# The next layer's modulation sums four steps later in VectorE's order

**Trace summary.** One profiled execution on the slowest core, in us unless ns is written; L12 is line 12 of the kernel. 1 busy time (PEld: TensorE's weight loads), 2 busy tenths in 40 slices (PEclk: granted clock), 3 DMA queues, 4 the chain that ended last, 5 costly groups with the idle time before them and its releaser, 6 DMA issues.

```text
span 4089.8 us, 55724 instructions; the slowest of 8 cores (4033.5 to 4089.8 us)
## 1 busy us (share of the span) xinstructions
PE 3390.9 (83%) x20322; PEld 1616.7 (40%) x20322; DVE 1667.6 (41%) x2270; ACT 1405.2 (34%) x1976; POOL 75.6 (2%) x139
## 2 busy tenths in 40 slices
PE   4878885758987988889996888877579999999999
PEld 2444442324443433334443444433234444444444
DVE  4355554546332342333412344545454433343332
ACT  3544453642211211112113555555523223322221
POOL 0000000000000000000000000000000000000000
PEclk9988887868998999999997999988689999999999
DMA  7745569657655465565435633272286554455333
GB/s 208 191 113 125 107 120 157 103 129 221 158 142 138 124 163 132 122 164 124 120 94 143 184 75 83 70 154 64 79 216 167 134 129 118 114 134 133 104 93 83
DMA packets 666761, 535.06 MB, mean 131 GB/s; under 512 B 198656, under 2 KB 596096, under 8 KB 666496
## 3 DMA queue, kind: packets, MB, share of 16 engines
q1 hardware_dynamic: 613904, 460.68, 42.5%
q0 software_dynamic: 42352, 37.24, 7.3%
q10 hardware_dynamic: 10240, 33.56, 3.3%
HBM read 488.91 MB, written 102.79 MB: 145 GB/s over the span
## 4 chain that ended last, share of the span: by engine, by line
PE 64%; DMA 10%; DVE 8%; ACT 7%; issue 7%; SPq 4%; another core or an unknown queue 0%; DVEq 0%; ACTq 0%; POOL 0%; POOLq 0%
PE psall L1061 26%; PE psall L1075 15%; PE psall L764 7%; DMA stgF<-w_ada 5%; PE psall L771 4%; PE psall L1033 4%; ACT SX L1219 2%; ACT lnd L1243 2%; DMA stg<-w_ada 1%; SPq L623 1%; DVE mixo L1574 1%; PE psall L971 1%; DVE vst L1456 1%; ACT lnd L1245 1%; DVE actb L1626 1%
## 5 line engine op out<-in xcount | busy, mean ns | idle before, releaser
L1061 PE MATMUL psall<-hT,wis 128*128 128x512 bf16 x5632 | 1292.7, 389 | 128.0 <-DVE actb L1626 125.0
L1061 PEld LDWEIGHTS psall<-hT,wis 128*128 128x128 bf16 x5632 | 557.4, 100 | 827.2 <-issue 205.0
L1075 PE MATMUL psall<-wosb,actb 128*128 128x512 bf16 x2816 | 641.0, 388 | 46.8 <-DVE actb L1626 38.9
L1219 ACT ACTIVATE SX<-psall 128x1024 bf16<-128x1024 f32 (+2 forms) x456 | 426.7, 959 | 459.1 <-PE psall L898 134.5
L1303 ACT ACTIVATE sil<-psall 128x512 f32<-128x512 f32 x352 | 210.0, 597 | 1081.9 <-PE psall L1061 1079.3
L1626 DVE TENSOR_TENSOR actb<-psall,sil 128x512 bf16<-128x512 f32 x352 | 242.3, 690 | 627.6 <-ACT sil L1303 627.6
L1075 PEld LDWEIGHTS psall<-wosb,actb 128*128 128x128 bf16 x2816 | 277.5, 100 | 385.6 <-issue 82.7
L764 PE MATMUL psall<-hT,wqk 128*128 128x512 bf16 x1536 | 390.5, 412 | 22.4 <-ACT SX L1219 12.6
L1033 PE MATMUL psall<-wout_sb,mxs 128*128 128x512 bf16 x1024 | 248.8, 388 | 13.4 <-DVE xt L1606 13.4
L764 PEld LDWEIGHTS psall<-hT,wqk 128*128 128x128 bf16 x1536 | 157.5, 105 | 221.5 <-issue 85.0
L771 PE MATMUL psall<-wT,hT 128*128 128x512 bf16 x1024 | 240.5, 385 | 2.7 <-ACT SX L1219 1.4
(11 more groups left out here) (118 smaller groups left out, 2641.6 us busy)
## 6 DMA issues: line engine op xcount, KB each, us to landing
wis<-wi_scr SPq DMA_DIRECT2D x352, 512.0 KB, 5.8
stg<-w_ada SPq DMA_DIRECT2D x48, 512.0 KB, 6.6
vu_scr<-vst SPq DMA_DIRECT2D x128, 192.0 KB, 2.0
stgF<-w_ada SPq DMA_DIRECT2D x48, 512.0 KB, 8.1
wi_scr<-w_ffn_in POOLq DMA_DIRECT2D x64, 352.0 KB, 7.3
xt<-w_ffn_out SPq DMA_DIRECT2D x44, 512.0 KB, 7.7
V<-vu_scr SPq DMA_DIRECT2D x108, 192.0 KB, 6.1
xt<-x SPq DMA_DIRECT2D x32, 512.0 KB, 6.5
```

The costliest lines, as they stand in the source:

```text
L1061: mm = e.matmul(pb[(j % 2) * 2 + gi], lhsT=wis[N % 3][:, gi, k, (j % 2) * 128:(j % 2) * 128 + 128], rhs=hT3[:, k, :], start=(k == 0), stop ...
L1075: mm = e.matmul(pb[4 + g % 2], lhsT=actb[:, j, s * 128:(s + 1) * 128], rhs=wosb[:, j, nh * 512:(nh + 1) * 512], start=(j == 0), stop=(j == ...
L1219: e.activation(out=SX[N % 4][:, :, 0:WDT[s]], in_=both[:, :, 0:WDT[s]], func=AF.Exp).then_inc(s_ex, 1)
```

**Old kernel.**

| | before |
|---|---|
| median of 3 runs | 4111.46 us (4084.78 to 4454.97) |
| the profiled execution's own time | 4091.39 us |
| its span, slowest core | 4089.8 us |
| TensorE busy | 3390.9 us (83%) |
| VectorE busy | 1667.6 us (41%) |
| ScalarE busy | 1405.2 us (34%) |
| chain that ended last: PE / DMA / DVE / ACT | 64% / 10% / 8% / 7% |
| of it, the line of the input products (L1061) | 26% |
| of it, the loads into `stgF` | 5% |

**Computes.**

```
c_act = silu(c)
for l in range(2):
    mod = c_act @ w_ada[l] + b_ada[l]              # w_ada[l]: 1024 x 6144
    sh1, sc1, g1, sh2, sc2, g2 = split(mod, 6)
    h   = rmsnorm(x, norm_mix[l]) * (1 + sc1) + sh1
    mix = mixers(h @ w_in[l]) @ w_out[l]
    x   = x + g1 * mix
    h2  = rmsnorm(x, norm_ffn[l]) * (1 + sc2) + sh2
    gate, up = split(h2 @ w_ffn_in[l], 2)          # 1024 -> 2 x 2816
    x   = x + g2 * ((silu(gate) * up) @ w_ffn_out[l])
y = rmsnorm(x, norm_final)
```

**Change tried.** On VectorE `next_ada` for the eight slices of a tile stands at steps 5, 7, ..., 19 where it stood at 1, 3, ..., 15. `mod_piece` goes from step 20 to behind the 22 steps, between the norm rows 1 and 2 of the next tile. On TensorE `ada_sum` goes from behind step 19 to behind step 21, ahead of the first `ffn_out`. SyncE's order is the same: it issues the load of slice `m` of a tile at step `2m`, behind the load of the FFN weights for three step pairs later.

```diff
 tensor_engine:
-                    if l == 0 and 1 <= tt <= 6 and j == 19:
-                        ada_sum(tt)
+                if l == 0 and 1 <= tt <= 6:
+                    ada_sum(tt)
                 for g in range(8):
                     ffn_out(tt, g)
...
 vector_engine:
                     if l == 0 and 1 <= tt <= 6:
-                        if j % 2 == 1 and j < 16:
-                            next_ada(8 * (tt - 1) + j // 2)
-                        if j == 20:
-                            e.wait_ge(s_adp, tt)
-                            mod_piece(1, tt - 1, pb[7])
+                        if j % 2 == 1 and 5 <= j < 21:
+                            next_ada(8 * (tt - 1) + (j - 5) // 2)
                     if tt + 1 < 8:
                         if j in PROJ_AT:
                             proj(tt + 1, PROJ_AT[j])
                         if j >= 20:
                             h2_row(tt + 1, j - 20)
+                if l == 0 and 1 <= tt <= 6:
+                    e.wait_ge(s_adp, tt)
+                    mod_piece(1, tt - 1, pb[7])
                 if tt + 1 < 8:
                     h2_row(tt + 1, 2)
                     h2_row(tt + 1, 3)
```

**Outcome.** New time over old: 0.9544, so faster.

The changed kernel takes 3910.74 us, the median of four runs (3894.53 to 3929.44). Its ratio to the kernel before is 0.9544, with a 95% interval of 0.9454 to 0.9634: 4.6% faster. Four runs of the kernel before beside it had a median of 4162.01 us, which holds disturbed runs; the ratio leaves those out, and it is what the text goes by. With 4104.95 us, the median of 19 runs of the kernel before beside the experiments, it is a gain of 187 us.

What follows compares the result with a forecast made beforehand. The prediction took TensorE to set the first FFN's pace, held in tiles 1 to 6 by VectorE's waits for slices. Six tiles at 27 us less give 165 us, from 4111 us to about 3945 us, range 3910 to 3995 us.

Steps and rivals of the forecast that it cites:

- TensorE runs two steps ahead of VectorE: First FFN, token tiles 1 to 6: of 312.9 us VectorE waits for slices, 119.9 us reach TensorE before the input matmuls.
- the clock rises when the waits go: First FFN, tiles 1 to 6: mean granted clock 0.92, against 0.99 in the second FFN, should rise without the waits.
- a load now waits 2 to 3 us for the sum that frees its buffer: Slice loads on SyncE: each waits until the sum two before it frees the buffer, costing 2 to 3 us.
- a distance of four input products and two projections: From slice load to sum, first FFN: 17 to 18 us covers 8.1 us median landing, not every longest one (18.7 us).
- the column sum behind the last input product is about neutral: TensorE, end of a tile's input products: 16 small matmuls moved there, where it sometimes waits, claimed about neutral.
- new tile: First FFN, tiles 1 to 6: each tile takes 138 to 139 us after the change, 27 us less, 165 us for six.
- denser DMA traffic: First FFN, tiles 1 to 6: same DMA traffic in less time, 1 to 2 us a tile above the second FFN's 137 us.
- The way to the other side: First FFN: loads still land late, SyncE issues FFN weights late, time stays at 4110 us; chance of within 2% 0.04.

**Why the prediction was right, and where its sizes were off.**

**The cause.** The gain is the distance between each slice's load and the sum that needs it. In the kernel before, a 512 KB slice was issued in the step of its sum and took 8.1 us at the median to land, and VectorE waited for it 45 times, 312.9 us in all, with the gate products of TensorE's next steps behind it in order. The change left 12 waits and 35.2 us. Two kernels show that the distance brings nearly all of the gain; the new place of the column sum adds a few tenths of a per cent. With the loads four steps earlier and all sums in their old place, the kernel took 3934 us (ratio 0.9583, 0.9529 to 0.9637). With the sums in their new place and the loads four steps later too, it took 4115 us (ratio 1.0025, 0.9989 to 1.0061). The change itself has 0.9544 (0.9454 to 0.9634).

**Forecast: TensorE runs two steps ahead of VectorE, so only the rest of a wait reaches it.** Right. Of 312.9 us on VectorE, 119.9 us reached the input products. With the sums moved by two steps, 78.8 us of waits were left in six tiles, and in five of them 33.0 us reached the input products.

**Forecast: the clock rises when the waits go.** Right, and it is over a quarter of the gain. Over five tiles the mean granted clock went from 0.93 to 0.99. TensorE's busy time for the same matmuls fell by 39.6 us (705.1 to 665.5) and its idle time by 107.9 us. After one stall of 4.07 us, 16 matmuls took 6.44 us where 3.61 us is usual; their weight loads came 0.43 us apart, and 512 columns at the 1.2 GHz level are 512 / 1.2 = 427 ns. The Trainium skill, "TensorE: Matmul & The Clock Gate", Part 1, describes a gate that lets TensorE run at 1.2 or at 2.4 GHz by how busy it has been, and gives 426.7 ns between cold matmuls of 512 columns; the 0.43 us of this trace agree. Its section "HAM oscillation — how this bites in real kernels" has a kernel in which waits for DMA bring the low clock back again and again. Here the DMA reaches TensorE by way of VectorE's order, with the same effect.

**Forecast: a load now waits 2 to 3 us for the sum that frees its buffer.** The mechanism is right, the size was too high. For the 48 loads SyncE waited for a buffer 17 times, 24.2 us in all, and never longer than 2.0 us. In one step SyncE's weight loads ended at 1363.32 us, VectorE's sum (1363.72 + 1.28) at 1365.00, and the slice's load began at 1365.07: held for 1.7 us. The Trainium skill, "DMA: Bandwidth & Descriptors", says in "Anatomy of one DMA — SWDGE (gpsimd) path" that DMA engines do not wait on semaphores and that the issuing sequencer does. The loads here are issued by SyncE and not by GpSimd, and its 17 waits agree. TensorE hardly felt them: it waited for FFN weights twice, 4.9 us in all.

**Forecast: a distance of four input products and two projections covers the median landing of 8.1 us, but not each of the longest.** Right. The distance is 17 to 18 us, the landings went up to 20.0 us, and 12 short waits are left, the longest of 5.1 us. A distance of two steps, about 9 us, is a little more than the 8.4 us that a slice then took at the median, and it is not enough: the kernel took 3962 us (ratio 0.9652, 0.9594 to 0.9709), where 3925 was expected from the median. VectorE waited up to 13.2 us for single slices.

**Forecast: the column sum behind the last input product is about neutral.** It helps by a little. TensorE's wait before the output products was 6.2 us in five tiles with it there and 14.9 us with it at step 19. With this part of the change alone the kernel had a ratio of 0.9961 (0.9931 to 0.9992). Without the waits for slices a tile took some 2 us less with it there (134.5 to 136.4 us over the eight cores) than with the loads moved up and it at step 19 (136.6 to 137.8 us).

**The sum.** The forecast was 138 to 139 us a tile, 27 us less in each of six, 165 us from 4111 us: 3945 us, with a range from 3910 us. Measured were 3910.74 us, 34 us less and 0.7 us inside the lower end of the range: the mechanism was right, but that the range still held the time was luck. Of the 34 us, 12 are the term "new tile": a tile took 136.4 us, 29.5 us less than before, which makes 177 us. Two things in it were mis-sized. The 1 to 2 us a tile for the denser DMA traffic do not show: at 169 GB/s TensorE's idle time was 16.3 us in 681.8 us, against 23.9 us in 750 us of the second FFN at 120 GB/s. And the column sum's new place, put at nothing, brought an estimated 2 us a tile. Another 10 us are the gain of 187 us beyond the six tiles' 177, well inside the interval of 37 us to either side. The rest is in the two ends: the forecast started from 4111 us, and the median of more runs is 4105 us; the median after, 3911 us, is 7 us below what the ratio makes of 4105 us. These parts cannot be given to a step of the kernel. The way to the other side, slices still late and SyncE held so long that FFN weights come late, did not happen.

**What to carry to other kernels.**

Where an engine on TensorE's path also consumes background loads in program order, measure the distance from a load's issue to its consumer in time and set it against the longest landings, not the median: here two steps (about 9 us) brought 3.5% and four (17 to 18 us) 4.6%, with a few tenths of a per cent from the column sum in both. With two buffers the distance can be had from either side, since moving the loads up (4.2%) and moving the consumers down (4.6%) are worth the same within their intervals. A stall of TensorE here cost more than its length, because the matmuls behind it ran at half the clock: count both.

**What the runs showed of the hardware.**

A load of 512 KB had landings between 5.6 and 20.0 us around a median of 9.1 us in one execution, with the DMA engines busy 68% of the time over the five tiles. The median did not follow the mean traffic of the stretch. On the slowest cores it was 8.1 us at 139 GB/s in the kernel before and 9.1 us at 169 GB/s in the changed one. But it was 7.5 us at 168 GB/s with the loads four steps earlier, and 8.9 us at 139 GB/s with only the column sum moved. Taking 107.9 us of TensorE's idle time out of five tiles also took away 39.6 us of slower matmuls, over a third more on top.
